# A decoder layer with 32 experts: one slot more for expert weights, and three of their pieces loaded among the gate weights

## The edit

The buffer `EA` of the recurrent branch, rows 4 to 7, gets the first piece of the first expert (piece 0). It is used once and not refilled; all later pieces move by one slot in the ring of eight, so that nine pieces can lie in SBUF before the experts begin. Piece 0 is issued just ahead of the raw load of gate (1, 3), piece 5 (ring slot 4) ahead of that of gate (0, 0), and piece 6 (ring slot 5) ahead of that of gate (0, 1), each behind the end of the recurrent branch. The other six of the nine stay where they were, four behind the last gate product and two behind `wo`. What lay in these rows of `EA` moves: `ysb` and the gain into constants that are no longer needed, the scratch of the squares into `xn`.

```diff
@@ -151,6 +151,7 @@
 QUADS = E // GROUP
 HALVES = E + 2
 PAIRS_E = E // 2 + 1
+AHEAD = 1
 RUN1 = 2
 RUN2 = 4
 
@@ -310,23 +311,32 @@
 
 
         slots = [ring[:, s, :] for s in range(PIECES)] + [A1[:, 2:6, :].rearrange("p a b -> p (a b)"), PY[:, :]]
+        ahead = [EA[:, 4:8, :].rearrange("p a b -> p (a b)")]
 
         def piece_slot(j, s):
 
-            return (PIECES * j + s) % SLOTS
+            return (PIECES * j + s - AHEAD) % SLOTS
 
         def piece_no(g, j, s):
 
-            return TURNS * g + (PIECES * j + s) // SLOTS
+            return TURNS * g + (PIECES * j + s - AHEAD) // SLOTS
+
+        def is_ahead(g, j, s):
+
+            return isinstance(g, int) and PIECES * (GROUP * g + j) + s < AHEAD
 
         def piece(eng, g, j, s):
 
+            if is_ahead(g, j, s):
+                eng.wait_ge(S(f"ahead_landed{s}"), 16)
+                return ahead[s]
             i = piece_slot(j, s)
             eng.wait_ge(S(f"slot_landed{i}"), 16 * piece_no(g, j, s) + 16)
             return slots[i]
 
-        def piece_used(ins, j, s):
-            ins.then_inc(S(f"slot_used{piece_slot(j, s)}"), 1)
+        def piece_used(ins, g, j, s):
+            if not is_ahead(g, j, s):
+                ins.then_inc(S(f"slot_used{piece_slot(j, s)}"), 1)
 
         def products(eng, g, j, s):
 
@@ -394,9 +404,9 @@
         xgT = merged[:, :, :].rearrange("p (b k) (e c) -> p b k (e c)", b=2, c=2 * CAP).rearrange("p b k (e c) -> p b (k e) c", c=2 * CAP)
         glu, sig = EA[:, 4, 0:W], EA[:, 4, W:2 * W]
         lin, actT = EA[:, 5, 0:W], EA[:, 5, W:2 * W]
-        ysb = EA[:, 6, 0:W]
+        ysb = const[:, 256:256 + W]
         usb = A1[:, 0, :]
-        ffn_gain = EA[:, 7, :]
+        ffn_gain = const[:, 768:768 + D]
         hnT = A1[:, 0:2, :].rearrange("p a (b t) -> p (a b) t", t=T)
         XG, U0, U1, TU, YB, C0, C1, GB = banks
         LO, HI = slice(0, CAP), slice(CAP, 2 * CAP)
@@ -850,7 +860,7 @@
                                          start=(kc == 0), stop=(kc == KC - 1))
                             if kc == KC - 1 and i == 0:
                                 ins.then_inc(S("u0_filled"), 1)
-                    piece_used(ins, j, s)
+                    piece_used(ins, gq, j, s)
                 scatter(n, 0)
                 for i in range(2):
                     pe.wait_ge(S("u_evac"), 2 * k + 1 + i)
@@ -872,7 +882,7 @@
                             ins = mm(YB[hs, :], actT[:, (2 * c + s) * CAP:(2 * c + s + 1) * CAP],
                                      w[:, c * D + half * W:c * D + (half + 1) * W],
                                      start=(s + c == 0), stop=(s + c == 4))
-                    piece_used(ins, j, 4 + s)
+                    piece_used(ins, gq, j, 4 + s)
 
             def serve(r):
                 pe.wait_ge(S("xg_evac"), r * HALVES)
@@ -1592,7 +1602,7 @@
             for t in range(NT):
                 for half in range(2):
                     drained(act, "wo", t, half)
-                squares(("ffn", t), 4 + t, 1, lambda j: x[:, t, :], lambda j: EA[:, 4 + t, :])
+                squares(("ffn", t), 4 + t, 1, lambda j: x[:, t, :], lambda j: xn[:, t, :])
             for t in range(NT):
                 act.wait_ge(S("top_ready"), t + 1)
                 a.activation(eqs[:, t, :], lgt[:, t, :], ACT.Exp, bias=small[:, t, 7:8]).then_inc(S("lexp_ready"), 1)
@@ -1762,14 +1772,21 @@
                 return w_kv[rows_, 0:W] if kind == "mk" else w_kv[rows_, W:2 * W]
 
             def load_piece(e, g, j, s):
-                i = piece_slot(j, s)
                 w1 = A["exp_w1"][0, bass.ds(e, 1), :, :].rearrange("o (k p j) n -> p (o k) (j n)", p=P, j=RUN1)
                 w2 = A["exp_w2"][0, bass.ds(e, 1), :, :].rearrange("o (k p j) n -> p (o k) (j n)", p=P, j=RUN2)
-
-                reached(sp, f"slot_used{i}", piece_no(g, j, s))
                 runs = 2 // RUN1 if s < 4 else 4 // RUN2
                 src = w1[:, runs * s:runs * (s + 1), :] if s < 4 else w2[:, runs * (s - 4):runs * (s - 3), :]
+                if is_ahead(g, j, s):
+                    sp.dma_start(ahead[s].rearrange("p (k n) -> p k n", k=runs), src).then_inc(S(f"ahead_landed{s}"), 16)
+                    return
+                i = piece_slot(j, s)
+                reached(sp, f"slot_used{i}", piece_no(g, j, s))
                 sp.dma_start(slots[i].rearrange("p (k n) -> p k n", k=runs), src).then_inc(S(f"slot_landed{i}"), 16)
+
+            def load_m(m):
+                load_piece(m // PIECES, 0, m // PIECES, m % PIECES)
+
+            EARLY = {("g", 1, 3): 0, ("g", 0, 0): AHEAD + 4, ("g", 0, 1): AHEAD + 5}
 
             def load_wo(half):
                 if half == 0:
@@ -1801,6 +1818,9 @@
                     sp.dma_start(memx, A["mem"].rearrange("o (t p) n -> p (o t) n", p=P)).then_inc(S("mem_landed"), 16)
                 if n == len(loads) - 1:
                     load_wo(0)
+                if name in EARLY:
+                    sp.wait_ge(S("yb_ready"), 1)
+                    load_m(EARLY[name])
                 src = source(*name)
                 dst = raw_slots[slot].rearrange("p (k n) -> p k n", n=src.shape[1])
                 sp.dma_start(dst, src.rearrange("(k p) n -> p k n", p=P)).then_inc(S(f"raw_landed{slot}"), 16)
@@ -1818,12 +1838,12 @@
 
             filled(sp, "gz", 0, KC - 1)
             filled(sp, "pj", 0, KC - 1)
-            for m in (0, 1, 2, 4, 5, 7, 3, 6):
-                if m == 3:
+            for i in (0, 1, 2, 7, 3, 6):
+                if i == 3:
                     filled(sp, "wo", NT - 1, 1)
-                load_piece(m // PIECES, 0, m // PIECES, m % PIECES)
-            for m in range(SLOTS, GROUP * PIECES):
-                load_piece(m // PIECES, 0, m // PIECES, m % PIECES)
+                load_m(AHEAD + i)
+            for m in range(SLOTS + AHEAD, GROUP * PIECES):
+                load_m(m)
 
             def load_groups(r, first):
                 with sp.Fori(first, QUADS) as g:
```

## What the kernel has to compute

```python
h = rms_norm(x, norm_mix[l])
z = h @ w_in[l]
y_a = dilated_mixture_attention(...)          # branch 0
y_b = rwkv7_time_mix(...)                     # branch 1, recurrent
y_c = memory_cross_attention(...)             # branch 2
gates = jax.nn.sigmoid(z[..., OFF_GATE:] + b_gate[l]).reshape(b, s, N_BRANCH, d)
branches = jnp.stack([y_a, y_b, y_c], axis=2)
proj = jnp.einsum('bsnc,ncd->bsnd', branches, w_branch[l])
merged = jnp.sum(gates * proj, axis=2)
x = x + merged @ w_out[l]
x = x + moe_ffn(rms_norm(x, norm_ffn[l]), router_w[l], router_b[l],
                exp_w1[l], exp_b1[l], exp_w2[l], exp_b2[l])

# inside moe_ffn, for the tokens of one expert e
u = x_pad[tok] @ w1[e] + b1[e]                # w1: 1024 x 2048
glu = jnp.minimum(u[:, :D_FF], SWIGLU_LIMIT)
lin = jnp.clip(u[:, D_FF:], -SWIGLU_LIMIT, SWIGLU_LIMIT)
act = glu * jax.nn.sigmoid(SWIGLU_ALPHA * glu) * (lin + 1.0)
return act @ w2[e] + b2[e]                    # w2: 1024 x 1024
```

## The kernel as it stood

| what | value |
|---|---|
| time, median of 3 runs | 1441.69 us (1441.5 to 1441.86) |
| the profiled execution: time, span | 1442.26 us, 1440.5 us |
| TensorE busy | 1305.8 us (91%) |
| VectorE, ScalarE, GpSimd busy | 501.0 us (35%), 286.9 us (20%), 70.3 us (5%) |
| DMA over the span | 465.26 MB, mean 323 GB/s |
| chain that ended last | PE 56%, DMA 30%, DVE 10% |

### Profiler output for the unedited kernel

How to read it: one execution, slowest core, us unless ns; L and a number is a source line. 1 busy time by engine, 2 the same in 40 slices (tenths; PEclk the granted TensorE clock), 3 DMA queues, 4 the chain that set the end, 5 groups by cost and what they waited for, 6 DMA issues and landing times.

```text
span 1440.5 us, 20242 instructions
## 1 busy us (share of the span) xinstructions
PE 1305.8 (91%) x8265; PEld 714.1 (50%) x8265; DVE 501.0 (35%) x899; ACT 286.9 (20%) x585; POOL 70.3 (5%) x115
## 2 busy tenths in 40 slices
PE   5999998989899899999999889889998989888996
PEld 5847887877798443433433333333333333333332
DVE  4575445555753332322322232123221231213212
ACT  4534335433431110100100110001000110001000
POOL 0011123212000000000000000000000000000000
PEclk9999999999999999999999999999999999999998
DMA  9323333313157969999999999999999999999994
GB/s 288 118 81 125 118 119 117 118 60 118 60 175 269 403 277 429 427 427 428 427 429 428 427 429 428 429 428 429 429 427 429 429 429 429 429 429 427 428 429 196
DMA packets 69380, 465.26 MB, mean 323 GB/s; under 512 B 5678, under 2 KB 25864, under 8 KB 44616
## 3 DMA queue, kind: packets, MB, share of 16 engines
q1 hardware_dynamic: 67796, 462.48, 78.6%
q10 hardware_dynamic: 1524, 1.93, 0.5%
HBM read 463.35 MB, written 1.05 MB: 322 GB/s over the span
## 4 chain that ended last, share of the span: by engine, by line
PE 56%; DMA 30%; DVE 10%; issue 2%; ACT 1%; POOL 1%; DVEq 0%; ACTq 0%; SPq 0%; POOLq 0%
DMA ring<-in_exp_w 29%; PE bank L849 16%; PE bank L872 10%; PE bank L553 4%; PE bank L741 3%; PE bank L451 3%; PE bank L452 3%; PE bank L453 3%; PE bank L466 2%; PE bank L468 2%; PE bank L467 2%; PE bank L753 2%; DVE EA L1328 2%; PE bank L824 2%; DVE x L1303 1%
## 5 line engine op out<-in xcount | busy, mean ns | idle before, releaser
L849 PE MATMUL bank<-ring,merged 128*64 128x512 f32 x1536 | 341.5, 594 | 31.6 <-DMA ring<-in_exp_w 31.0
L1303 DVE TENSOR_TENSOR x<-x,bank 128x512 f32<-128x512 f32 x132 | 84.5, 681 | 679.6 <-PE bank L824 679.6
L849 PEld LDWEIGHTS bank<-ring,merged 128*64 128x64 f32 x1536 | 107.9, 137 | 260.2 <-issue 194.4
L872 PE MATMUL bank<-ring,EA 128*64 128x512 f32 x768 | 170.1, 595 | 24.0 <-DVE EA L1342 24.0
L1390 ACT ACTIVATE A<-bank 128x512 f32<-128x512 f32 x90 | 52.4, 598 | 478.0 <-PE bank L849 455.3
L924 DVE TENSOR_TENSOR w_lo<-ring,w_hi 128x1024 fp32r<-128x1024 f32 x78 | 97.0, 1252 | 93.0 <-ACT w_hi L1390 92.8
L872 PEld LDWEIGHTS bank<-ring,EA 128*64 128x64 f32 x768 | 53.5, 137 | 139.3 <-issue 108.5
L1390 ACT ACTIVATE w_hi<-ring 128x1024 fp32r<-128x1024 f32 x78 | 81.9, 1056 | 109.0 <-PE bank L468 67.9
L451 PE MATMUL bank<-h_hi,w_hi 128*128 128x256 f32 x304 | 91.5, 301 | 4.4 <-DVE w_lo L924 4.4
L1390 ACT ACTIVATE EA<-bank 128x512 f32<-128x512 f32 (+1 forms) x75 | 36.6, 492 | 290.5 <-PE bank L872 245.0
L452 PE MATMUL bank<-h_lo,w_hi 128*128 128x256 f32 x304 | 87.1, 287 | 0.0
(11 more groups left out here) (253 smaller groups left out, 1359.4 us busy)
## 6 DMA issues: line engine op xcount, KB each, us to landing
ring<-in_exp_w SPq DMA_DIRECT2D x144, 2048.0 KB, 31.8
PY<-in_exp_w SPq DMA_DIRECT2D x24, 2048.0 KB, 32.3
A<-in_exp_w SPq DMA_DIRECT2D x24, 2048.0 KB, 30.8
ring<-in_w_in SPq DMA_DIRECT2D x39, 1024.0 KB, 5.2
ring<-in_w_branch SPq DMA_DIRECT2D x6, 1024.0 KB, 5.4
ring<-in_w_mem_kv SPq DMA_DIRECT2D x4, 1024.0 KB, 5.2
A<-in_w_out SPq DMA_DIRECT2D x1, 2048.0 KB, 8.0
ring<-in_w_out SPq DMA_DIRECT2D x1, 2048.0 KB, 8.5
```

What stands on the lines that cost most here:

```text
L849: ins = mm(bank[hs, :], xgT[:, j // 2, kc, j % 2 * CAP:(j % 2 + 1) * CAP], w[:, row * 2 * D + c * W:row * 2 * D + (c + 1) * W], start=(kc ...
L872: ins = mm(YB[hs, :], actT[:, (2 * c + s) * CAP:(2 * c + s + 1) * CAP], w[:, c * D + half * W:c * D + (half + 1) * W], start=(s + c == 0), ...
L1303: tt(x[:, t, s], x[:, t, s], (C0, C1)[half][:, :], ALU.add).then_inc(S("c_added"), 1)
```

## Timing with the edit

New time over old: 1.0126, so slower.

| | before | after |
|---|---|---|
| time, median | 1441.78 us (1441.5 to 1444.75, 4 runs) | 1461.22 us (1459.47 to 1461.99, 4 runs) |
| ratio, 95% interval | | 1.0126, 1.0114 to 1.0138 |
| profiled execution: time, span | 1442.26 us, 1440.5 us | 1461.41 us, 1459.6 us |

A forecast was written before the change was run, and what follows sets the result against it. Bounds: weight transfer in the expert stage; in the gate stage, full TensorE, with gate weights sharing one DMA queue. Waits of 8.8 + 2.5 us, less 0 for the ninth piece, add 11.3 us: forecast 1453.0 us, range 1444.0 to 1458.0.

The forecast's parts named there:

- The cause: Gate stage: gate loads queued behind expert pieces in one DMA queue land late and TensorE waits; 11.3 us in all.
- The ninth piece: Expert stage: removes only the first refill of a burst, its 4.9 us fall into a hole near 535 us; gain 0.
- One slip: Expert stage refills: the queue runs dry near 535 us, 3 x 4.9 = 14.7 us behind about 518.4 us.
- The first wait: Gate stage: second gate load 9.8 us later, near 417.8 us; attention copies at about 419.2 us; TensorE idle 8.8 us.
- The step that mattered: ScalarE, gate stage: attention probability copies stand behind the late split, coming at about 419.2 instead of 410.42 us.
- The second wait: Gate stage: third piece moves a split to about 433.6 us, usable near 435.9, wanted at 433.4; TensorE waits 2.5 us.

## Afterwards

### Why the prediction missed the range

The prediction said: three expert pieces ahead of gate loads make those late, TensorE waits 8.8 and 2.5 us, the ninth piece gives nothing, together 11.3 us and 1453.0 us. The kernel took 1461.2 us (1458.3 us when measured again, 15.6 us above the kernel before). The main cause of the measured outcome is the one it named, the place of the pieces in the one DMA queue: with the same kernel and no piece ahead of a gate load, the loss was gone (0.9997 times the kernel before). The step that failed is the price of the two waits. The sum charged each with its length and nothing for what follows it at the lower clock (4.5 us behind the two waits in the trace), and it had 2.5 us for a second wait of 4.6 us. Another 2.0 us came in the routing.

**The cause holds.** With all nine pieces issued behind the gates, and the rest of the change left in, the kernel took 0.9997 times the kernel before. With two pieces among the gate weights but behind the two loads that are wanted first, 0.9998. With one piece ahead of one gate load, 1.0047, 6.7 us. With all three as in the change, 1.0126 and, measured again, 1.0099. The Trainium skill, "DMA: Bandwidth & Descriptors", section "Queues, rings and completion order", says that on each DMA engine descriptors are consumed in ring order. The trace agrees: a gate load issued at 402.75 us behind two pieces and another gate load was taken up by ScalarE at 416.76 us, 14.0 us later. In the kernel before, the same load was taken up 7.2 us after its issue (400.79 to 407.99 us).

**The ninth piece: right.** The prediction counted 0: the refills come in bursts, the ninth piece takes away the first refill, and the stream runs dry ahead of the next burst. From the first expert product to the end the changed kernel took 929.9 us and the kernel before 929.2 us, and the kernel with the ninth slot alone 930.4 us. The first refill was issued 7.25 us behind the first expert product (529.72 to 536.97 us) and not 3.69 us behind it (511.26 to 514.95 us), so most of a piece's 4.9 us went there. The rest went into the hole: the stream fell to 164 GB/s between 553 and 556 us, just ahead of the next burst. One slip didn't matter: 14.7 us behind 518.4 us is 533.1 us, not near 535 us.

**The first wait: nearly right in length.** Predicted 8.8 us; the trace has 7.7 us at the attention products and 0.6 us just ahead of them at a transpose, with the copies of the attention probabilities starting at 418.07 us against the predicted 419.2 us. The step that mattered was that these copies stand, in ScalarE's order, behind the split of the late gate load (ScalarE's rounding of it): they needed nothing late themselves.

**The second wait: mis-sized.** Predicted 2.5 us, measured 4.6 us. The prediction delayed the load by a piece at the full rate, 4.9 us. From the issue of this group to the split it took 12.2 us (433.47 to 445.64) against 5.4 us before (423.34 to 428.71), so 6.8 us more. The queue moved 337 GB/s on average between 434 and 442 us and 357 GB/s from there to 445.6 us, not 428. So it had moved about 4.0 MB by then, where the piece and this load are 3.15 MB: a part of the load behind them had come as well. How much of the 1.9 us beyond the piece's 4.9 us each of the two makes stays open.

**The clock: the step that was left out.** The prediction charged each wait its own length and nothing behind it. In the trace of the kernel after, the granted clock was 0.50 (1.2 GHz) behind the first wait and 0.52 from 448 to 450 us behind the second, and the 24 attention products behind the first took 5.49 us in place of 2.86 us. The stretch with the first wait, from the fourth to the seventh group of branch products of branch 1's gates, grew by 11.1 us, of which 8.3 us is idle time. The next stretch, with the second wait, grew by 6.3 us, of which 4.6 us is idle. The rest, 4.5 us, is put to work at the lower clock. With independent products in both waits the clock stayed at 1.00 there and the same 24 products took 3.15 us. The Trainium skill, "TensorE: Matmul & The Clock Gate", section "HAM oscillation — how this bites in real kernels", tells of matmuls that start at the low clock after a wait for data; the rows here agree.

**The routing: 2.0 us more, in no term of the sum.** From the first product of `wo` to the first expert product the kernel after took 51.3 us, the kernel before 49.3 us. The 16 products of the second gather took 3.80 us against 2.07 us, as the clock came back to 1.00 later than before. In the traces of the three kernels whose first two gate loads came in time it was 49.4 to 49.5 us. With both waits filled, one trace had 51.3 us and the other 49.4 us. So this term isn't tied to a lower clock behind the waits, and it comes and goes from one execution to the next; what decides it stays open.

How much is lost in a given execution varies. Ten executions of the changed kernel ran from 1453.3 us at a mean granted clock of 0.986 to 1462.0 us at 0.976. The fastest of them is where the prediction put the kernel, which is luck of that execution and not a sum that was right; the four of the first measurement took 1459.5 us and more. But the kernel with the ninth slot alone, which has neither wait, ran from 1437.3 to 1447.2 us, so a scatter of this size is no sign of the waits by itself. The Trainium skill, "TensorE: Matmul & The Clock Gate", section "What's actually happening", says that the window by which the clock is judged is free-running and doesn't reset with the kernel; that fits a clock that falls and rises at other places from one execution to the next, but no run here isolates it. Filling both waits with independent products made the way from the fourth group of branch products to `wo` 3.5 us shorter (76.9 against 80.5 us), but the medians of six executions each were 1457.7 and 1458.3 us, which doesn't tell them apart. That the lower clock lengthens the products behind a wait is shown; its mean share of the loss isn't settled.

**The sum.** In the profiled executions of the kernels before and after: 12.9 us of new waits (7.7 + 0.6 + 4.6), 4.5 us of work at the lower clock behind them, 2.0 us in the routing, 0.6 us behind it, less 1.0 us by which the kernel after was ahead at the start of all this: 19.0 us of the 19.1 us between the spans.

### What to carry to other kernels

A prefetch on a queue that also feeds the critical engine belongs behind the loads that are wanted soonest, in a stretch where the queue is empty; two pieces cost about 12.7 us ahead of the two gate loads (by the difference of 19.4 and 6.7 us), and nothing right behind them. Ask what stands behind the late load in the order of each engine, not only who reads it. Before counting a buffer more as a gain, look at when the stream that bounds the end starts and where it has holes; and when a change opens a wait of some microseconds on TensorE, add the work that may follow it at half the clock.

### What was not expected of the hardware

- One and the same kernel ran from 1453.3 to 1462.0 us, the fastest at a mean granted clock of 0.986 and the slowest at 0.976. The kernel before stayed within 1440.4 to 1447.3 us, and the one with the ninth slot alone ran from 1437.3 to 1447.2 us.
- Issuing a DMA took SyncE 2.9 us at 399.81 us, with a branch load, a piece and a gate load issued within the 6.5 us ahead of it, and 2.6 us at 434.33 us, behind a piece and a gate load issued within 0.9 us. The other issues of these two groups took 0.34 to 0.44 us. The next gate load was issued only behind the first of these two, at 402.75 us.
- With independent products in TensorE's wait, the late gate load took 15.3 us from issue in both traces, against 14.0 and 14.1 us with TensorE idle. Why was not tried.
